# GpSimd in place of VectorE for the first head's softmax multiply in grouped and banded attention units of more than 512 columns

## The chip, the cores and the metric

The kernel runs on one core of a Trainium2 chip. Its engines are TensorE (PE, with its weight loads shown apart as PEld), VectorE (DVE), ScalarE (ACT), GpSimd (POOL) and SyncE (SP), each with its own instruction queue that it works off in order; they wait for each other through semaphores. The metric is the device time of one execution in microseconds. Before the change three runs gave 2583.05, 2585.65 and 2578.41 us, median 2583.05 us.

## The reference

Two blocks of two layers each work on 512 latent tokens (x) and 256 context tokens, model width 1024, everything in float32. The parts that matter here are the three attention stages:

```
# first block, layer 0 ("even"): 8 MLA heads, then 8 grouped heads on 2 key/value heads
def attend(q, k, v):                       # blocks of 128 queries
    s = einsum('bqgrd,bsgd->bgrqs', qi, k) * scale
    p = softmax(s, axis=-1)
    return einsum('bgrqs,bsgd->bqgrd', p, v)
# out = concat(mla, grouped) @ w_out; x = x + gate * out

# second block, layers 0 and 1 ("win0", "win1"): banded attention with a sink logit
s_loc = where(|qpos - kpos| <= 128, q k^T, -inf);  s_ctx = q kc^T
p = sink_softmax(concat([s_ctx, s_loc]), sink)     # e / (sum(e) + exp(sink - m))
a = p[ctx] vc + p[local] vs
# a is gated, joined with a Fourier mix and a short convolution, then @ w_out
```

Between these lie projections, a chunked mLSTM, gated feed-forward layers and norms. They are long chains of matrix products.

## The kernel before, in words

The program is one list of phases, and each engine runs through that list in order with its own code (the functions `_(eng)` below `@block.tensor`, `.scalar`, `.vector`, `.gpsimd`, `.sync`). There is no scheduler: the order on an engine is the order of the code, and `step(...)` turns a named event into a semaphore value that others wait for. A matrix product in float32 is made of three products of rounded halves (lines 1097 to 1099: HH·WH, HL·WH, HH·WL), so every activation is held as a high part HH and a low part HL.

An attention phase is a list of *units* (`attn_pairs`), 48 in "even". A unit is a pair of heads s = 0, 1 for one tile of 128 queries over L key columns. In "even" units 0 to 23 are MLA, units 24 to 47 are grouped (`split` is true): first 8 with L = 256, then 16 with L = 768. The banded units of "win0" and "win1" are `split` too: L is 256 or 512, and 640 for the two middle query tiles, which makes 8 units of 640 columns in each of the two stages. For unit u:

- PE computes the scores of both heads into two PSUM areas (line 1279; in banded units lines 1289 and 1291 add mask and sink). It waits until ScalarE has read the scores of the unit before out of the same area.
- DVE takes the negative row maximum (`negmax`, line 2206), ACT the exponential with its row sum l (line 1732), into a tile T in SBUF; there are four such tiles, so two units at a time.
- DVE takes 1/l (line 2222) and multiplies T by it in place (`scale`, line 2224), head by head.
- PE transposes the scaled T (`turn`, line 1317, waits for `scaled`), ACT copies the transposed halves out of PSUM (line 1742; every second unit DVE takes one of them, line 2215), and two units later PE multiplies by V (`pv`, line 1330).
- The output of two units is split into HH and HL by ACT and DVE (lines 1752, 2238), or, in banded units, gated by DVE (line 2234).

PE's order in a loop is scores(u+1), turn(u), pv of an earlier pair of units. DVE's order is the output of an earlier pair (every second unit), negmax(u+1) of both heads, its share of the copies, then reciprocal and multiply of unit u+1, head 0 and head 1.

GpSimd has few instructions. In "even" it makes, once the last MLA output is there, the high and low parts of the MLA output: for k = 0 to 3 a cast OTF to HH (line 2324) and a subtraction to HL (line 2326), marked `attended, k`. The output projection that follows the phase takes its eight k in order, and PE waits for `attended, k` ahead of the first product of each k. In "win0" and "win1" GpSimd does the same with OSG (lines 2335, 2337) after the last unit. Elsewhere it makes DH and DL in the feed-forward layers (lines 2350, 2352). SyncE loads weights through a ring.

Of the kernel before, what the change touches and what calls it, by code (L numbers as in the profile page):

```python
# [18 lines left out]
ALU = mybir.AluOpType  # L19
# [337 lines left out]
def build_program(nc, dram, step):  # L357
# [9 lines left out]
    def sb(name, shape, off, dt=F32):  # L367
        return nc.alloc_sbuf_tensor_at(name, shape, dt, offset=base + int(off * kb))
# [11 lines left out]
    T = [sb(f"T{i}", [P, TOK], 173 + 3 * i)[:, :] for i in range(6)]  # L380
# [8 lines left out]
    STAT = sb("STAT", [P, 64], rest + 0.0625)  # L389
# [101 lines left out]
    def modcol(blk):  # L491
        return [0, 96, 192, 240][blk]
# [9 lines left out]
    def attn_pairs(which):  # L502

        pairs_of = []

        def pair(**kw):
            kw["b"], kw["r"] = len(pairs_of) // 2, len(pairs_of) % 2
            kw["nt"] = kw["L"] // P
            kw["wide"] = kw["L"] + (kw["sink"] is not None)
            pairs_of.append(kw)  # L510

        if which == "even":
            for hp in range(HEADS // 2):
                for qt in range(6):
                    L = CTX if qt < 2 else TOK
                    pair(q=[MQ[:, 2 * hp + s, qt * P:qt * P + P] for s in range(2)], L=L, mask=None, sink=None, split=False,
                         k=[(0, L, [MK[:, 2 * hp + s, 0:L] for s in range(2)])], out=(hp, qt),
                         v=[[VM[:, i, (2 * hp + s) * 64:(2 * hp + s) * 64 + 64] for i in range(L // P)] for s in range(2)])
            for qt in range(6):
                L = CTX if qt < 2 else TOK  # L520
                for j in range(4):
                    pair(q=[GQ[64 * s:64 * s + 64, j, qt * P:qt * P + P] for s in range(2)], L=L, mask=None, sink=None, split=True,
                         k=[(0, L, [GK[64 * s:64 * s + 64, 0, 0:L] for s in range(2)])], out=(j, qt),
                         v=[[VG[:, i, 64 * s:64 * s + 64] for i in range(L // P)] for s in range(2)])
        else:
            l = int(which[3])
            t0 = 0 if l == 0 else CTX
            for qt in range(t0 // P, 6):
                beside = [i for i in (qt - 1, qt + 1) if 2 <= i < 6] if qt >= 2 else []
                own = [qt] if qt >= 2 else []  # L530
                tiles = beside + [0, 1] + own
                n = len(beside) * P
                ks, mask = [], None
                if own:
                    first = [1 if i < qt else 2 for i in beside]
                    mask = BAND[:, first[0]:first[-1] + 1, :]
                    ks.append((0, n, [SK[64 * s:64 * s + 64, 0, beside[0] * P:beside[-1] * P + P].rearrange("p (t x) -> p t x", x=P)[:, 0::2, :] for s in range(2)]))
                ks.append((n, CTX, [SK[64 * s:64 * s + 64, 0, 0:CTX] for s in range(2)]))
                if own:
                    ks.append((n + CTX, P, [SK[64 * s:64 * s + 64, 0, qt * P:qt * P + P] for s in range(2)]))  # L540
                for j in range(4):
                    c = l * HEADS + j
                    sinks = [SINKR[:, 3, c + 4 * s:c + 4 * s + 2] for s in range(2)]
                    pair(q=[SQT[64 * s:64 * s + 64, j, qt * P - t0:qt * P - t0 + P] for s in range(2)], k=ks, L=len(tiles) * P,
                         mask=mask, sink=sinks, split=True, out=(j, qt),
                         v=[[SV[:, i, 64 * s:64 * s + 64] for i in tiles] for s in range(2)])
        return pairs_of
# [9 lines left out]

    def evicted_by_vector(p, s, half):
        return p % 2 == 0 and s == 0 and half == 1

    def attn_pt(w, x, s, half):

        a, b = attn_half(x, half)
        return (PTE if w == "even" else PTW)[x["b"] % 2][:, a:b, 2 * s + x["r"], :]
# [31 lines left out]
    def fall(d):  # L596

        return HX[:, 6 + d, :]
# [814 lines left out]
    def _(eng):  # L1413
# [221 lines left out]
        for pi, p in enumerate(phases):  # L1635
# [78 lines left out]
            elif p[0] == "attn":  # L1714
# [45 lines left out]
                for u in range(n):  # L1760
                    if u >= 4 and u % 2 == 0:
                        out(u // 2 - 2)
                    evict(u, 0, 0)
                    if u + 1 < n:
                        exps(u + 1, 0)
                        exps(u + 1, 1)
                    if not evicted_by_vector(u, 0, 1):
                        evict(u, 0, 1)
                    evict(u, 1, 0)
                    evict(u, 1, 1)  # L1770
# [47 lines left out]
    def _(eng):  # L1818
        dve = Engine(eng, "dve_done", step)
        V = nc.vector  # L1820
# [262 lines left out]
        for pi, p in enumerate(phases):  # L2083
# [90 lines left out]
            elif p[0] == "norm":  # L2174
# [6 lines left out]
                for s in range(2):  # L2181
                    c = modcol(q["blk"]) + 2 * q["scale"] + s
# [15 lines left out]
            elif p[0] == "attn":  # L2198
                w = p[1]
                prs = attn_pairs(w)  # L2200
# [16 lines left out]
                def scale(p, s):  # L2217
                    x = prs[p]
                    st = 12 * (p % 4)
                    l, t = STAT[:, st + 6 + s:st + 7 + s], T[2 * (p % 2) + s][:, 0:x["L"]]  # L2220
                    dve.wait_ge(*step("exp", w, p, s))
                    V.reciprocal(STAT[:, st + 10 + s:st + 11 + s], l).then_inc(*dve.mark())
                    dve.wait_ge(*dve.own())
                    TS(t, t, STAT[:, st + 10 + s:st + 11 + s], None, ALU.mult).then_inc(*dve.mark("scaled", w, p, s))  # L2224

# [39 lines left out]
            elif p[0] == "fourier":  # L2265
                l = p[1]
# [3 lines left out]
                for f in range(2):  # L2270
                    pr = uses[0] % 2
                    uses[0] += 1
                    for s, at, size in ((0, 0, LAT), (1, LAT, CTX))[0:2 - l]:
                        h, c = size // 2, pairs[pr][:, at:at + size // 2 + 1]
# [12 lines left out]
            elif p[0] == "merge":  # L2287
                l = p[1]
# [5 lines left out]
            elif p[0] == "post":  # L2294

                l = p[1]
# [3 lines left out]
                for s in range(2):  # L2300
                    c = modcol(2 + l) + 2 * 16 + s
# [9 lines left out]
    @block.gpsimd  # L2311
    def _(eng):
        pool = Engine(eng, "pool_done", step)
        for p in phases:
            if p[0] == "attn":
                w = p[1]
                prs = attn_pairs(w)
                if w == "even":

                    last = max(i for i, x in enumerate(prs) if not x["split"])  # L2320
                    pool.wait_ge(*step("s", w, last, 1))
                    pool.wait_ge(*step("oread", w, prs[last]["b"]))
                    for k in range(4):
                        nc.gpsimd.tensor_copy(HH[:, k, :], OTF[:, k, :]).then_inc(*pool.mark())
                        pool.wait_ge(*pool.own())
                        nc.gpsimd.tensor_tensor(HL[:, k, :], OTF[:, k, :], HH[:, k, :].bitcast(F32), ALU.subtract).then_inc(*pool.mark("attended", k))
                else:

                    l = int(w[3])
                    t0 = 0 if l == 0 else CTX  # L2330
                    n = TOK - t0
                    pool.wait_ge(*step("gated", l))
                    pool.wait_ge(*step("pv", w, len(prs) // 2 - 1))
                    for k in range(4):
                        nc.gpsimd.tensor_copy(HH[:, k, t0:TOK], OSG[:, k, 0:n]).then_inc(*pool.mark())
                        pool.wait_ge(*pool.own())
                        nc.gpsimd.tensor_tensor(HL[:, k, t0:TOK], OSG[:, k, 0:n], HH[:, k, t0:TOK].bitcast(F32), ALU.subtract).then_inc(*pool.mark("merged", l, k))
            elif p[0] == "mlstm":
                for i in range(4):
                    for d in range(2):  # L2340
                        pool.wait_ge(*step("fallread", i, d))
                        nc.gpsimd.tensor_tensor(QA[:, i, d, :], LQ[:, i, :], fall(d), ALU.mult).then_inc(*pool.mark("qa", i, d))
            elif p[0] == "jobs":
                for j in p[1]:
                    if j.kind == "val":

                        i, n, at = j.more["i"], TOK - j.t0, j.more["at"]
                        pool.wait_ge(*step("val", j.layer, i))
                        pool.wait_ge(*pool.own())
                        nc.gpsimd.tensor_copy(DH[:, at, 0:n], T[2 + i % 2][:, 0:n]).then_inc(*pool.mark())  # L2350
                        pool.wait_ge(*pool.own())
                        nc.gpsimd.tensor_tensor(DL[:, at, 0:n], T[2 + i % 2][:, 0:n], DH[:, at, 0:n].bitcast(F32), ALU.subtract).then_inc(*pool.mark("hidr", j.layer, i))
                        pool.also("hid", j.layer, j.more["g"], at)
# [164 lines left out]
```

## Time and profile before

| | us |
|---|---|
| three timed runs | 2583.05, 2585.65, 2578.41 (median 2583.05) |
| the profiled execution: its span, first to last instruction | 2584.8 |
| the profiled execution's own time | not recorded apart from the span |
| PE busy in the span | 2457.2 (95%), weight loads 1967.1 (76%) |
| DVE busy | 1531.9 (59%) |
| ACT busy | 949.5 (37%) |
| POOL busy | 164.3 (6%) |
| the multiply at line 2224, all 176 | 93.0 |

The busy shares are means over very different stages. The "even" attention lies at about 289 to 501 us of the span, "win0" at 2083 to 2188 us and "win1" at 2433 to 2509 us. The timeline gives for each instruction its start, its duration, the engine, the line, what it writes and reads, and in brackets how long its engine had been idle before it and what ended that idle time. A line such as 1279 stands for both scores of a unit, since equal neighbours are merged.

### The profile page before, as it was taken

How to read it: one execution, taken by the hardware profiler on the slowest of the kernel's cores; microseconds unless marked ns; L12 is line 12 of the kernel's file. 1: busy time of each engine (PE TensorE's matmuls, PEld its weight loads, DVE VectorE, ACT ScalarE, POOL GpSimd, SP SyncE). 2: the span in 40 equal slices, each digit the busy share in tenths (PEclk: the TensorE clock that was granted, in tenths of full speed). 3: DMA queues.
4: the chain of work that ended last, by engine and by line, in shares of the span. 5: the costliest groups of instructions: out<-in, count | busy, mean ns of one | idle time of the engine just before them, and what ended most of it. 6: DMA issues, size and time to landing. Idle time of an engine off the chain costs nothing.

```text
span 2584.8 us, 33643 instructions
## 1 busy us (share of the span) xinstructions
PE 2457.2 (95%) x13742; PEld 1967.1 (76%) x13742; DVE 1531.9 (59%) x2431; ACT 949.5 (37%) x1718; POOL 164.3 (6%) x124
## 2 busy tenths in 40 slices
PE   6998899999999999999999889999999999989997
PEld 3875565688888888888886767887778867868775
DVE  4256667648776776665426588878762245363454
ACT  4355556523122121234234332322353145343352
POOL 0000001001101011100001011201100001000010
PEclk9999999999999999999999899999999979999999
DMA  6232100023333332312120144454322110112301
GB/s 239 90 127 88 39 1 1 9 90 106 125 128 105 132 112 95 104 58 74 58 82 1 66 149 169 148 171 152 123 69 66 66 62 1 50 43 84 115 1 65
DMA packets 67001, 223.61 MB, mean 87 GB/s; under 512 B 7328, under 2 KB 11040, under 8 KB 66208
## 3 DMA queue, kind: packets, MB, share of 16 engines
q1 hardware_dynamic: 63504, 211.51, 24.3%
q10 hardware_dynamic: 3344, 9.96, 1.1%
q8 instruction: 108, 1.77, 0.3%
q14 instruction: 45, 0.37, 0.0%
HBM read 219.34 MB, written 2.10 MB: 86 GB/s over the span
## 4 chain that ended last, share of the span: by engine, by line
PE 85%; DVE 8%; ACT 3%; DMA 3%; issue 1%; ACTq 0%; SPq 0%; DVEq 0%
PE pair L1097 21%; PE pair L1098 21%; PE pair L1099 21%; PE pair L1279 5%; PE side L1330 4%; PE pair L1317 3%; DMA RAW<-in_w 3%; DVE ACC L1979 1%; DVE T L1988 1%; PE side L1317 1%; DVE HL L1994 1%; PE pair L1123 1%; PE pair L1155 1%; DVE WL L1836 1%; PE pair L773 1%; PE pair L1377 1%
## 5 line engine op out<-in xcount | busy, mean ns | idle before, releaser
L1097 PE MATMUL pair<-HH,WH 128*128 128x512 f32 (+1 forms) x2496 | 882.0, 353 | 29.2 <-DVE HL L1994 22.9
L1098 PE MATMUL pair<-HL,WH 128*128 128x512 f32 (+1 forms) x2496 | 870.7, 349 | 0.0
L1099 PE MATMUL pair<-HH,WL 128*128 128x512 f32 (+1 forms) x2496 | 869.8, 348 | 0.0
L1429 ACT CAST WH<-RAW 128x1024 fp32r<-128x1024 f32 (+4 forms) x286 | 271.5, 949 | 875.4 <-DMA RAW<-in_w 872.5
L1836 DVE TENSOR_TENSOR WL<-RAW,WH 128x1024 fp32r<-128x1024 f32 (+4 forms) x286 | 314.2, 1099 | 459.6 <-ACT WH L1429 448.6
L1097 PEld LDWEIGHTS pair<-HH,WH 128*128 128x128 f32 x2496 | 477.2, 191 | 105.7 <-DVE HL L1994 30.3
L1099 PEld LDWEIGHTS pair<-HH,WL 128*128 128x128 f32 x2496 | 477.1, 191 | 60.2
L1098 PEld LDWEIGHTS pair<-HL,WH 128*128 128x128 f32 x2496 | 477.7, 191 | 59.3 <-issue 1.2
L1979 DVE SCALAR_TENSOR_TENSOR ACC<-MODW,CVF,ACC 128x512 f32<-128x512 f32 x364 | 324.9, 950 | 0.0
L1097 PE MATMUL pair<-DH,WH 128*128 128x512 f32 (+1 forms) x624 | 227.6, 365 | 4.7 <-DVE X L1905 3.7
L1098 PE MATMUL pair<-DL,WH 128*128 128x512 f32 (+1 forms) x624 | 220.3, 353 | 0.0
L1099 PE MATMUL pair<-DH,WL 128*128 128x512 f32 (+1 forms) x624 | 220.1, 353 | 0.0
L2206 DVE TENSOR_REDUCE STAT<-pair 128x1 f32<-128x768 f32 (+4 forms) x176 | 124.2, 736 | 77.1 <-PE pair L1279 76.0
L1097 PEld LDWEIGHTS pair<-DH,WH 128*128 128x128 f32 x624 | 118.6, 190 | 30.4 <-DVE X L1905 8.0
L1099 PEld LDWEIGHTS pair<-DH,WL 128*128 128x128 f32 x624 | 118.3, 190 | 16.7
L1098 PEld LDWEIGHTS pair<-DL,WH 128*128 128x128 f32 x624 | 118.6, 190 | 16.2
L1732 ACT ACTIVATE T<-pair,STAT 128x768 f32<-128x768 f32 (+4 forms) x176 | 126.0, 724 | 12.5 <-DVE STAT L2206 11.6
L1905 DVE SCALAR_TENSOR_TENSOR X<-pair,MOD,X 128x512 f32<-128x512 f32 x120 | 75.5, 657 | 62.8 <-PE pair L1099 62.8
L2350 POOL CAST DH<-T 128x768 fp32r<-128x768 f32 (+1 forms) x44 | 44.5, 1012 | 1058.6 <-DVE T L1899 900.7
L1870 DVE SCALAR_TENSOR_TENSOR T<-pair,PAR,T 128x255 f32<-128x255 f32 (+1 forms) x78 | 51.5, 661 | 77.8 <-ACT T L1495 59.0
L2224 DVE TENSOR_SCALAR T<-T,STAT 128x256 f32<-128x256 f32 (+3 forms) x176 | 93.0, 528 | 6.2
L1317 PE MATMUL pair<-CONST,T 128*128 128x128 f32 x506 | 93.3, 295 | 3.1 <-DVE T L2224 0.9
(317 smaller groups left out, 2518.5 us busy)
## 6 DMA issues: line engine op xcount, KB each, us to landing
RAW<-in_w SPq DMA_DIRECT2D x242, 512.0 KB, 3.5
MODW<-in_w SPq DMA_DIRECT2D x104, 512.0 KB, 4.4
RAW<-in_w SPq DMA_DIRECT2D x48, 384.0 KB, 3.1
RAW<-in_w SPq DMA_DIRECT2D x16, 256.0 KB, 2.6
DFL<-in_dft_lat ACTq DMA_DIRECT2D x4, 1024.0 KB, 7.9
X<-in_x ACTq DMA_DIRECT2D x8, 384.0 KB, 11.0
out_x<-X SPq DMA_DIRECT2D x8, 256.0 KB, 2.0
RAW<-in_w SPq DMA_DIRECT2D x8, 192.0 KB, 2.3
```

The lines of the kernel that those rows point to most:

```text
L1097: mm(out[0:j.m, c:e], wh[k], a, start=k == 0, stop=False)
L1098: mm(out[0:j.m, c:e], wh[k], b, start=False, stop=False)
L1099: ins = mm(out[0:j.m, c:e], wl[k], a, start=False, stop=k == j.k - 1)
L1279: last[s] = mm(pairs[s][:, a:b], x["q"][s], k[s], start=not masked, stop=True, tile_position=pos)
L1317: ins = nc.tensor.transpose(attn_turned(c)[:, (i - a) * P:(i - a) * P + P], T[2 * (p % 2) + s][:, i * P:i * P + P], IDENT)
L1330: ins = mm(out[64 * s:64 * s + 64, :], x["v"][s][i], pt, start=i == 0, stop=i == x["nt"] - 1, tile_position=(0, 64 * s))
L1429: nc.scalar.copy(WH[:, j.n % NRING, 0:c], RAW[:, j.n % NRING, 0:c]).then_inc(*act.mark("hi", j.n))
L1732: A(T[2 * (p % 2) + s][:, 0:x["wide"]], pairs[s][:, 0:x["wide"]], AF.Exp, bias=STAT[:, st + 2 + s:st + 3 + s], accum_out=STAT[:, st + 6 + ...
L1836: TT(WL[:, j.n % NRING, 0:c], RAW[:, j.n % NRING, 0:c], WH[:, j.n % NRING, 0:c].bitcast(F32), ALU.subtract).then_inc(*dve.mark("lo", j.n))
L1979: STT(acc, w, c, acc, ALU.mult, ALU.add).then_inc(*dve.mark("msum", j.b, k, v))
L2206: V.tensor_reduce(nm, pairs[s][:, 0:x["wide"]], AX, ALU.max, negate=True).then_inc(*dve.mark("nmax", w, p, s))
L2224: TS(t, t, STAT[:, st + 10 + s:st + 11 + s], None, ALU.mult).then_inc(*dve.mark("scaled", w, p, s))
```

## The change

In units that are `split` and have L > 512, head 0's multiply by 1/l moves from VectorE to GpSimd. VectorE still takes the reciprocal, now with a named mark on which GpSimd waits; GpSimd's multiply gives the mark `scaled` on which PE waits. These are 16 grouped units of 768 columns and 16 banded units of 640, one instruction in each. On GpSimd's queue the new loop stands first in its attention branch, ahead of the wait and of the eight instructions that make HH and HL from the attention output.

```diff
+    def scaled_by_pool(x, s):
+        return x["split"] and x["L"] > 512 and s == 0
...
                     dve.wait_ge(*step("exp", w, p, s))
-                    V.reciprocal(STAT[:, st + 10 + s:st + 11 + s], l).then_inc(*dve.mark())
+                    V.reciprocal(STAT[:, st + 10 + s:st + 11 + s], l).then_inc(*dve.mark("reciprocal", w, p, s))
+                    if scaled_by_pool(x, s):
+                        return
                     dve.wait_ge(*dve.own())
                     TS(t, t, STAT[:, st + 10 + s:st + 11 + s], None, ALU.mult).then_inc(*dve.mark("scaled", w, p, s))
...
             if p[0] == "attn":
                 w = p[1]
                 prs = attn_pairs(w)
+                for p, x in enumerate(prs):
+                    for s in range(2):
+                        if scaled_by_pool(x, s):
+                            t, c = T[2 * (p % 2) + s][:, 0:x["L"]], 12 * (p % 4) + 10 + s
+                            pool.wait_ge(*step("reciprocal", w, p, s))
+                            nc.gpsimd.tensor_scalar(t, t, STAT[:, c:c + 1], None, ALU.mult).then_inc(*pool.mark("scaled", w, p, s))
                 if w == "even":
```

VectorE's queue in two grouped units of 768 columns, before (T_57 to T_60 are the four tiles T, even names and odd names by unit and head; STAT holds maxima, sums and reciprocals):

```order
L2222 RECIPROCAL STAT<-STAT 128x1
L2224 TENSOR_SCALAR T_57<-T_57,STAT 128x768
L2222 RECIPROCAL STAT<-STAT 128x1
L2224 TENSOR_SCALAR T_58<-T_58,STAT 128x768
L2238 TENSOR_TENSOR HL<-side,HH 128x2x128
L2206 TENSOR_REDUCE STAT<-pair 128x1 x2
L2215 COPY PTE_87<-side 128x3x128
L2222 RECIPROCAL STAT<-STAT 128x1
L2224 TENSOR_SCALAR T_59<-T_59,STAT 128x768
L2222 RECIPROCAL STAT<-STAT 128x1
L2224 TENSOR_SCALAR T_60<-T_60,STAT 128x768
```

The same two units on VectorE now:

```order
L2225 RECIPROCAL STAT<-STAT 128x1 x2
L2229 TENSOR_SCALAR T_58<-T_58,STAT 128x768
L2243 TENSOR_TENSOR HL<-side,HH 128x2x128
L2209 TENSOR_REDUCE STAT<-pair 128x1 x2
L2218 COPY PTE_87<-side 128x3x128
L2225 RECIPROCAL STAT<-STAT 128x1 x2
L2229 TENSOR_SCALAR T_60<-T_60,STAT 128x768
```

The multiplies of T_57 and T_59 are gone, so the two reciprocals of a unit stand side by side; nothing else on this engine changes its place.

GpSimd's queue at the attention phase "even", before (OTF is the MLA output, ISA an instruction without a tile):

```order
L2311 UNCONDITIONAL_BRANCH
L2324 CAST HH<-OTF 128x768
L2326 ISA
L2326 TENSOR_TENSOR HL<-OTF,HH 128x768
L2324 CAST HH<-OTF 128x768
```

The same place now, from the last two of the sixteen multiplies on (the ISA instruction stands ahead of the first of them):

```order
L2328 TENSOR_SCALAR T_57<-T_57,STAT 128x768
L2328 TENSOR_SCALAR T_59<-T_59,STAT 128x768
L2335 CAST HH<-OTF 128x768
L2337 TENSOR_TENSOR HL<-OTF,HH 128x768
L2335 CAST HH<-OTF 128x768
```

The eight instructions on OTF, which were GpSimd's first work in the program, now stand behind all sixteen multiplies of the grouped units.

## Rows read from the trace of the kernel before

**Rows 1.** The page, part 4: shares of the chain that ended last.

```profile
PE 85%; DVE 8%; ACT 3%; DMA 3%; issue 1%; ACTq 0%; SPq 0%; DVEq 0%
```

**Rows 2.** Timeline of a grouped unit of 768 columns: start, us, engine, instruction, [idle].

```profile
452.00 0.16 DVE L2222 RECIPROCAL STAT<-STAT 128x1 f32<-128x1 f32 x1 [0.19 <-ACT T L1732]
...
452.94 1.56 PE L1279 MATMUL pair<-GK,GQ 64*128 64x512 f32 x8
453.08 0.62 DVE L2224 TENSOR_SCALAR T<-T,STAT 128x768 f32<-128x768 f32 x1
...
454.29 0.42 DVE L2238 TENSOR_TENSOR HL<-side,HH 128x256 fp32r<-128x256 f32 x1 [0.58 <-ACT HH L1752]
...
454.43 0.55 PE L1317 MATMUL side<-CONST,T 128*128 128x128 f32 x3
454.63 1.81 DVE L2206 TENSOR_REDUCE STAT<-pair 128x1 f32<-128x768 f32 x2
...
456.50 0.89 ACT L1732 ACTIVATE T<-pair,STAT 128x768 f32<-128x768 f32 x1
...
457.48 1.61 PE L1279 MATMUL pair<-GK,GQ 64*128 64x512 f32 x8
```

**Rows 3.** Timeline of a banded unit of 640 columns, VectorE.

```profile
2135.04 0.16 DVE L2222 RECIPROCAL STAT<-STAT 128x1 f32<-128x1 f32 x1 [0.22 <-ACT T L1732]
...
2137.54 1.56 DVE L2206 TENSOR_REDUCE STAT<-pair 128x1 f32<-128x641 f32 x2 [0.64 <-PE pair L1279]
```

**Rows 4.** Timeline where GpSimd's copies lie beside grouped units of 256 columns.

```profile
407.36 0.35 DVE L2224 TENSOR_SCALAR T<-T,STAT 128x256 f32<-128x256 f32 x1
...
407.95 0.70 PE L1279 MATMUL pair<-GK,GQ 64*128 64x256 f32 x4
408.07 0.38 ACT L1754 ACTIVATE OTF<-side 128x256 f32<-128x256 f32 x1 [0.44 <-PE side L1330]
...
408.59 0.82 POOL L2324 CAST HH<-OTF 128x768 fp32r<-128x768 f32 x1 [408.15 <-ACT OTF L1754]
...
409.49 1.81 POOL L2326 TENSOR_TENSOR HL<-OTF,HH 128x768 fp32r<-128x768 f32 x1
...
409.94 1.51 DVE L2224 TENSOR_SCALAR T<-T,STAT 128x256 f32<-128x256 f32 x1
...
410.12 0.79 PE L1279 MATMUL pair<-GK,GQ 64*128 64x256 f32 x4
...
421.38 2.01 PE L1279 MATMUL pair<-GK,GQ 64*128 64x512 f32 x8
```

**Rows 5.** GpSimd's groups by line and shape: count, busy us, mean ns, idle.

```profile
L2352 POOL TENSOR_TENSOR DL<-T,DH 128x768 fp32r<-128x768 f32 x22 | 46.7, 2121 | 1.8
...
L2337 POOL TENSOR_TENSOR HL<-OSG,HH 128x768 fp32r<-128x768 f32 x4 | 7.2, 1808 | 0.3
...
L2335 POOL CAST HH<-OSG 128x768 fp32r<-128x768 f32 x4 | 3.3, 822 | 325.6 <-DVE OSG L2234 325.6
```

**Rows 6.** Timeline around the end of "even" and the start of the output projection.

```profile
493.26 0.15 DVE L2222 RECIPROCAL STAT<-STAT 128x1 f32<-128x1 f32 x1
...
500.92 0.50 PE L1097 MATMUL pair<-HH,WH 128*128 128x512 f32 x1
...
502.57 1.23 DVE L1836 TENSOR_TENSOR WL<-RAW,WH 128x1024 fp32r<-128x1024 f32 x1 [0.71 <-ACT WH L1429]
...
503.11 0.39 PE L1097 MATMUL pair<-HH,WH 128*128 128x512 f32 x1
```

**Rows 7.** Timeline of PE: two of its longer waits.

```profile
239.18 1.53 PE L1123 MATMUL pair<-T,CONST 128*128 128x512 f32 x4 [2.06 <-ACT T L1488]
...
575.50 0.39 PE L1097 MATMUL pair<-HH,WH 128*128 128x256 f32 x1 [2.41 <-DVE HL L1994]
```

**Rows 8.** Stretches behind these waits: us, PE, PEld, DVE, ACT, POOL, granted clock, DMA, GB/s.

```profile
239.20:241.00 1.80, 1.80 (x6) 1.19 (x7) 0.43 (x1) 0.58 (x2) 0.00 (x0) 1.00 0.03 9
...
577.00:580.00 3.00, 3.00 (x17) 3.00 (x16) 2.93 (x5) 1.45 (x2) 0.00 (x0) 0.53 0.00 0
```

## The prediction

> **What bounds the kernel now.** I read the chain that ended last, then the timeline of the attention stages, where the change lies, then GpSimd's groups, and last the place where the moved instructions are waited for. The chain is PE for 85% and DVE for 8% [rows 1]; so time that DVE is spared counts only where PE waits for DVE. The reader should see in the timeline of a grouped unit that this is not so at line 2224 [rows 2]. The period of a unit is 457.48 - 452.94 = 4.54 us, from scores to scores. It is filled by a closed loop: PE's scores at 452.94, DVE's row maxima from 454.63, the two exponentials of which the second runs from 456.50 to 457.39, and with their end the next scores at 457.48, since these go into the PSUM areas that the exponentials read. Reciprocal and multiply are a branch of this loop: the multiplies end at 453.08 + 0.62 = 453.70, PE's transposes take their result at 454.43, and DVE then sits idle for 0.58 us until 454.29. In a banded unit DVE sits idle for 0.64 us before its maxima [rows 3]. Both heads' multiplies are on time already; what they cost is hidden.
>
> **The change part by part.**
>
> Removed from DVE: 16 multiplies of 768 columns at 0.62 us [rows 2], 9.9 us, and 16 of 640 columns at less. All of it lies in the branch with slack, so it gives 0. It could shorten the loop only if the maxima waited for DVE's multiplies, and both idle times above say that they wait for other engines.
>
> Added on GpSimd: 32 multiplies. The trace has no such instruction there, so I bound it. From below: the cast of 768 columns, one input and one output like the multiply, 0.82 us. From above: the subtraction with two inputs, 1.81 us, or 2.12 us beside a busy DVE [rows 5]. I take 0.90, near the cast, because the operand count is what tells these rows apart.
>
> Added as a wait: GpSimd waits for the reciprocal. From ACT's end at 408.07 + 0.38 = 408.45 to GpSimd's start at 408.59 it was 0.14 us [rows 4]. In the grouped unit the multiply on GpSimd then runs from 452.16 + 0.14 = 452.30 to 453.20. Behind it on GpSimd's queue stand the next multiplies, one every 4.54 us, and behind the last the eight copies. PE waits for it at 454.43, so 1.2 us are left. Head 0 is ready later than before, and nothing waits for it.
>
> DVE's own multiply of head 1 now runs beside GpSimd's. What this does is in the trace: the multiply of 256 columns takes 0.35 us alone and took 1.51 when it was issued at 409.94, during GpSimd's subtraction; it ended at 411.45, 0.15 after the subtraction's end at 411.30 [rows 4]. So DVE stood still until GpSimd had finished, and some 0.20 us of its fixed part had passed in the meantime. With 768 columns 0.62 - 0.20 = 0.42 would be left: head 1 is ready at 453.20 + 0.42 = 453.62, against 453.70 before. The limit for GpSimd's price follows: 454.29 - 0.42 - 452.30 = 1.57 us, from which on DVE's next instruction is late. In the banded unit GpSimd starts at 2135.04 + 0.16 + 0.14 = 2135.34; with some 0.35 us left of head 1's multiply and an output instruction of 0.42 on DVE, 2137.54 - 0.77 - 2135.34 = 1.43 us are free for an instruction of 640 columns. At 0.90 both stages give 0; at 1.81 the grouped units lose up to 16 x 0.24 = 3.8 us and the banded ones (1.81 x 640/768 = 1.51) up to 16 x 0.08 = 1.3, bound above. Below zero I allow nothing, since no loop runs through the removed multiply.
>
> The Trainium skill (SBUF — State Buffer, "Who interferes with whom") says that a VectorE instruction in a mode with two ports and a GpSimd instruction block each other for the whole instruction, whichever is issued second. By that rule the limit is the 1.57 us worked out above; if the two only shared the port, it would be PE's need at 454.43, about 2.0 us, and the slower rival below would start later. The 1.51 us row agrees with the rule.
>
> Moved: GpSimd's eight copies of the MLA output. This is where I expect time to change, in two places of opposite sign.
>
> First, they no longer lie beside the grouped units of 256 columns. There they hold up DVE's multiplies as shown, and PE and ACT with them: the four units from 410.12 to 421.38 take 11.26 us, while the unit before, from 407.95 to 410.12, takes 2.17 [rows 4]. Four at 2.17 would be 8.68: a gain of at most 2.6 us. If two of the four pay for their output subtraction, 0.42 each [rows 2], it is 1.7. I take 2.1.
>
> Second, they are late. GpSimd's last multiply starts at 493.26 + 0.15 + 0.14 = 493.55 and ends at 494.45 [rows 6]. A cast and subtraction take 409.49 - 408.59 + 1.81 = 2.71 us [rows 4], so k = 0 is ready at 497.2, k = 1 at 499.9, k = 2 at 502.6, k = 3 at 505.3, seen by PE at 505.4. PE starts the output projection at 500.92 and needs k = 3 at 503.11 [rows 6], the fourth of eight steps of about 0.73. PE loses 2.3 us there. With GpSimd's multiply at 0.82 and no other losses it would be 2.2. Above: DVE makes the low half of a weight from two SBUF inputs at 502.57 [rows 6], and a subtraction on GpSimd beside such work takes 2.12, not 1.81 [rows 5]; with each of the last instructions so delayed I get 3.2. I take 2.6. This also swallows a delay of the last unit (head 0 at 494.45 instead of 493.41 + 0.62 = 494.03), since PE would only come earlier to the same wait. Nothing else covers it: after this phase PE is the chain again [rows 1].
>
> The wait has a second price. After a PE wait of 2.06 us the granted clock stayed at 1.00; after one of 2.41 us it was 0.53 in the stretch from 577 to 580, near the lower of its two levels, 1.2 of 2.4 GHz, before it came back [rows 7, 8]. That stretch loses 3.0 x 0.47 = 1.4 us. The new wait is as long as these two, so I take half, 0.7, and keep 0 and 1.4.
>
> The sum: 2.6 + 0.7 - 2.1 = +1.2 us, from -0.4 (2.2 - 2.6) to +2.9 (3.2 + 1.4 - 1.7). On the profiled execution with its span of 2584.8 this is 2586.0. That span lies 1.75 above the median of the three runs, 2583.05, inside their spread; set on the median the forecast is 2584.3. A difference of 0.3%, 7.7 us, is about what a measurement of this kernel can tell from none, so I forecast no visible change.
>
> **Rivals.**
>
> *GpSimd's multiply is slow, and the loops wait for it (slower).* Place: DVE's multiply of head 1, held until GpSimd ends, and with it the maxima behind it on DVE's queue. At 2.12 us the grouped units lose 16 x (2.12 - 1.57) = 8.8; the banded ones, at 1.77 each, up to 16 x (1.77 - 1.43) = 5.4, the copies come 1.2 later: some 14 more than the forecast, about 2598. It decides from about 1.9 us per 768 columns on. For it: even a row of 2.12 us exists for this width [rows 5], and a scalar per partition has to be fetched. Against it: those rows have two wide inputs, the multiply has one. Chance 0.08.
>
> *The first multiply on GpSimd waits for its code (slower, but not visibly).* In the order the ISA instruction now stands ahead of the first multiply. Before, it stood between the first cast and the first subtraction, and these lie at 408.59 + 0.82 = 409.41 and 409.49, 0.08 apart [rows 4], which prices it at nothing. A pause of a whole unit, 4.54 us [rows 2], less the 1.2 of slack, would add 3.3: 2587.6. Chance 0.05. The Trainium skill (GPSIMD Engine Reference, "Instruction dispatch") gives about 6 us for the first call of a newly loaded kernel; the estimate from that would be 6 - 1.2, near +5. The 0.08 us does not agree with it.
>
> *The late copies are hidden (a little faster).* If GpSimd is quicker than I think or PE comes later to k = 3, only the gain at the units of 256 columns is left: -2.1 to -2.6, about 2580.7. For it: k = 0 and 1 are in time and k = 2 misses by a few tenths. Against it: k = 3 misses by 2.3 with the undisturbed rows. Chance 0.07.
>
> The forecast has the remaining 0.80.
>
> **How the numbers follow.** The forecast and the two small rivals lie between 2580.4 and 2588; the three runs before lie 4.6 below and 2.6 above their median, and I allow the same around these. That gives 2578 to 2591, which leaves out the slow rival. Faster by over 0.3% (under 2575.3) needs the hidden copies and a lucky measurement: 0.04. Slower by over 0.3% (over 2590.8): the slow rival, 0.08, and a little of the others, 0.10 together. The same: 0.86.
>
> **What would show it.** GpSimd's multiplies should stand at about 0.9 us for 768 columns, each starting 0.14 after the reciprocal; DVE's multiply of head 1 should look longer or equal, and end at GpSimd's end plus some 0.4. The period of grouped units should stay at 4.54. The units of 256 columns should run at 2.2 to 2.4 us with multiplies of 0.35. At the fourth step of the first output projection PE should wait 2 to 3 us for GpSimd's subtraction, with a possible stretch at the lower clock behind it. I am wrong if the period of the grouped or banded units changes by more than 0.1 us, if PE does not wait at that step, or if the time leaves the range.

## The result, and the profile after

Twenty runs of the changed kernel have a median of 2587.37 us (2577.33 to 2590.66), twenty of the kernel before 2582.30 us (2575.79 to 2590.32). The ratio is 1.0023 with a 95% interval of 1.0014 to 1.0031: the change costs 3.6 to 8.0 us. The forecast was 2584.3, that is +1.2, within 2578 to 2591. The time lies in the range, and "within 0.3%" holds for the ratio, but the cost is some four times the forecast's.

The two profiled executions say the opposite at first sight: the span is 2580.7 us after and 2584.8 before. Single executions of either kernel spread over 13 to 15 us, and the spread goes with TensorE's granted clock: the fastest of the twenty runs of the changed kernel, 2577.33 us, had 0.982 on the mean, the slowest, 2590.66 us, 0.977. Part of that lies in places that the change does not touch. The stretch from 2105 to 2125 us, in which GpSimd has no work in either kernel, shows it (us, busy times of PE, PEld, DVE, ACT, POOL, granted clock, DMA share, GB/s), first before, then after:

```profile
2105.00:2125.00 20.00, 20.00 (x94) 12.92 (x94) 10.12 (x29) 7.73 (x31) 0.00 (x0) 0.56 0.01 2
```

```profile
2105.00:2125.00 20.00, 19.12 (x130) 12.55 (x130) 13.32 (x37) 10.74 (x39) 0.00 (x0) 0.90 0.01 2
```

The clock there is 0.56 in one and 0.90 in the other. So I do not compare spans. I compare the stage that the change touches, piece by piece, from starts that the timelines give. The chain of the changed kernel now has GpSimd in it:

```profile
PE 82%; DVE 9%; ACT 4%; DMA 2%; POOL 1%; issue 1%; SPq 0%; ACTq 0%; DVEq 0%; POOLq 0%
```

GpSimd's groups after the change (count, busy us, mean ns, idle) answer to [rows 5]:

```profile
L2328 POOL TENSOR_SCALAR T<-T,STAT 128x768 f32<-128x768 f32 x16 | 35.3, 2204 | 458.5 <-DVE STAT L2225 458.5
...
L2328 POOL TENSOR_SCALAR T<-T,STAT 128x640 f32<-128x640 f32 x16 | 30.2, 1885 | 559.6 <-DVE STAT L2225 559.6
...
L2337 POOL TENSOR_TENSOR HL<-OTF,HH 128x768 fp32r<-128x768 f32 x4 | 8.1, 2032 | 0.3
```

The multiply of 768 columns takes 2.20 us, that of 640 columns 1.89. The last row is the subtraction of the moved copies, 2.03 on the mean where its like took 1.81 [rows 5].

A grouped unit of 768 columns after the change, timeline, answering to [rows 2]:

```profile
454.29 0.15 DVE L2225 RECIPROCAL STAT<-STAT 128x1 f32<-128x1 f32 x1
454.54 2.20 POOL L2328 TENSOR_SCALAR T<-T,STAT 128x768 f32<-128x768 f32 x1 [2.64 <-DVE STAT L2225]
...
455.04 1.56 PE L1282 MATMUL pair<-GK,GQ 64*128 64x512 f32 x8
455.18 0.67 DVE L2229 TENSOR_SCALAR T<-T,STAT 128x768 f32<-128x768 f32 x1
...
456.63 1.82 DVE L2209 TENSOR_REDUCE STAT<-pair 128x1 f32<-128x768 f32 x2 [0.78 <-PE pair L1282]
...
456.79 0.88 PE L1320 MATMUL pair<-CONST,T 128*128 128x128 f32 x6 [0.20 <-POOL T L2328]
...
459.85 1.56 PE L1282 MATMUL pair<-GK,GQ 64*128 64x512 f32 x8
```

GpSimd ends at 454.54 + 2.20 = 456.74 and PE, idle for 0.20 us, starts its transposes at 456.79. The period is 459.85 - 455.04 = 4.81 us, where [rows 2] has 4.54. From the fifth of the fifteen periods on this is so in every second unit; the others, in which DVE makes no copy ahead of the reciprocal, keep 4.54 (of the first four, three grow by some 0.13). The unit of [rows 2] is one without the copy. In the kernel before, the unit behind it has the copy, and there the reciprocal comes later:

```profile
456.36 0.55 DVE L2215 COPY PTE<-pair 128x384 f32<-128x384 f32 x1
...
456.82 0.15 DVE L2222 RECIPROCAL STAT<-STAT 128x1 f32<-128x1 f32 x1
...
459.02 0.87 PE L1317 MATMUL pair<-CONST,T 128*128 128x128 f32 x6
```

From the reciprocal's end to PE's transposes it is 459.02 - 456.97 = 2.05 us here, and 454.43 - 452.16 = 2.27 us in the unit of [rows 2]. GpSimd starts 0.10 after the reciprocal (454.54 behind 454.44), so 1.95 and 2.17 us are left for its multiply. A multiply of 2.20 is late by a quarter of a microsecond in the one kind of unit and by next to nothing in the other. DVE's multiply at 455.18 lies wholly inside GpSimd's and takes 0.67 us.

A banded unit after the change, answering to [rows 3]:

```profile
2130.51 1.89 POOL L2328 TENSOR_SCALAR T<-T,STAT 128x640 f32<-128x640 f32 x1 [266.78 <-DVE STAT L2225]
...
2131.22 0.55 DVE L2229 TENSOR_SCALAR T<-T,STAT 128x640 f32<-128x640 f32 x1
...
2132.74 1.56 DVE L2209 TENSOR_REDUCE STAT<-pair 128x1 f32<-128x641 f32 x2 [0.64 <-PE pair L1282]
```

Here nothing is late: DVE still sits idle for 0.64 us before its maxima, as before.

The grouped units of 256 columns without GpSimd beside them, answering to [rows 4]:

```profile
408.77 0.79 PE L1282 MATMUL pair<-GK,GQ 64*128 64x256 f32 x4
...
409.05 0.35 DVE L2229 TENSOR_SCALAR T<-T,STAT 128x256 f32<-128x256 f32 x1
...
418.10 2.00 PE L1282 MATMUL pair<-GK,GQ 64*128 64x512 f32 x8
```

The multiply takes 0.35 us, and the four units take 418.10 - 408.77 = 9.33 us, 11.26 before.

The end of the attention stage and the start of the output projection, answering to [rows 6]:

```profile
491.95 2.21 POOL L2328 TENSOR_SCALAR T<-T,STAT 128x768 f32<-128x768 f32 x1 [2.64 <-DVE STAT L2225]
...
494.21 0.55 PE L1320 MATMUL side<-CONST,T 128*128 128x128 f32 x3 [1.69 <-POOL T L2328]
...
501.00 0.50 PE L1100 MATMUL pair<-HH,WH 128*128 128x512 f32 x1
...
502.67 1.35 DVE L1839 TENSOR_TENSOR WL<-RAW,WH 128x1024 fp32r<-128x1024 f32 x1 [0.72 <-ACT WH L1432]
...
503.02 2.66 POOL L2337 TENSOR_TENSOR HL<-OTF,HH 128x768 fp32r<-128x768 f32 x1
...
505.74 0.50 PE L1100 MATMUL pair<-HH,WH 128*128 128x512 f32 x1 [2.37 <-POOL HL L2337]
```

PE waits 1.69 us for GpSimd's last multiply before the last transposes, and 2.37 us at the fourth step of the projection for the last subtraction, which took 2.66 us beside DVE's split of a weight at 502.67.

The sums below use five starts in each trace: the scores of the fourth unit before the first of 768 columns (410.12 before, 408.77 after), those of the first unit of 768 columns (421.38, 418.10), those of the last unit (489.38, 487.91), the first product of the projection (500.92, 501.00), and DVE's first use of a finished projection block (509.59, 512.35).

| piece, us | before | after | difference |
|---|---|---|---|
| four units of 256 columns | 11.26 | 9.33 | -1.93 |
| fifteen periods of 768 columns | 68.00 | 69.81 | +1.81 |
| last unit to the projection | 11.54 | 13.09 | +1.55 |
| first block of the projection | 8.67 | 11.35 | +2.68 |
| together | 99.47 | 103.58 | +4.11 |

+4.11 lies inside the measured 3.6 to 8.0.

### The profile page after: what moved, and what is told of

It reads as the page before. It is cut to its first block, busy times and chain, and to the rows that moved or that the text cites. A ratio compares the mean times of both kernels' runs of the same rounds, so it can differ in the third digit from the quotient of the medians.

```text
span 2580.7 us, 33659 instructions
## 1 busy us (share of the span) xinstructions
PE 2447.5 (95%) x13742; PEld 1958.5 (76%) x13742; DVE 1511.6 (59%) x2399; ACT 949.4 (37%) x1718; POOL 230.5 (9%) x156
## 4 chain that ended last, share of the span: by engine, by line
PE 82%; DVE 9%; ACT 4%; DMA 2%; POOL 1%; issue 1%; SPq 0%; ACTq 0%; DVEq 0%; POOLq 0%
PE pair L1100 21%; PE pair L1101 21%; PE pair L1102 21%; PE pair L1282 4%; PE side L1333 3%; DMA RAW<-in_w 2%; PE pair L1320 2%; DVE ACC L1982 1%; DVE T L1991 1%; DVE HL L1997 1%; PE side L1320 1%; ACT T L1735 1%; PE pair L1126 1%; PE pair L1158 1%; DVE WL L1839 1%; POOL T L2328 1%
## 5 line engine op out<-in xcount | busy, mean ns | idle before, releaser
L2328 POOL TENSOR_SCALAR T<-T,STAT 128x768 f32<-128x768 f32 (+1 forms) x32 | 65.4, 2045 | 1018.1 <-DVE STAT L2225 1018.1
```

Of the source, the lines that this page charges most:

```text
L2328: nc.gpsimd.tensor_scalar(t, t, STAT[:, c:c + 1], None, ALU.mult).then_inc(*pool.mark("scaled", w, p, s))
```

## The experiments

Each was timed against the kernel before on the same chip. The table has the same four pieces for each, as differences from the kernel before, their sum, and the ratio measured. The texts that follow say what each run was to tell.

| kernel | 256 | 768 | last | projection | sum, us | ratio (95%) |
|---|---|---|---|---|---|---|
| the change | -1.93 | +1.81 | +1.55 | +2.68 | +4.1 | 1.0023 (1.0014 to 1.0031) |
| copies first | 0.00 | +1.80 | +1.55 | -0.01 | +3.3 | 1.0016 (1.0004 to 1.0028) |
| banded only | 0.00 | +0.04 | 0.00 | -0.02 | 0.0 | 0.9998 (0.9986 to 1.0010) |
| late copies only | -1.92 | +0.02 | +0.01 | +4.93 | +3.0 | 1.0017 (1.0005 to 1.0029) |
| copies in slots | -1.92 | +0.02 | 0.00 | -0.02 | -1.9 | 0.9991 (0.9979 to 1.0004) |
| the same again | -1.92 | +0.03 | 0.00 | -0.02 | -1.9 | 0.9987 (0.9976 to 0.9998) |
| product of two tensors | -1.93 | -0.01 | +0.89 | +5.84 | +4.8 | 1.0014 (1.0004 to 1.0024) |
| constant | -1.93 | +1.10 | +1.47 | +2.66 | +3.3 | 1.0021 (1.0011 to 1.0030) |
| second head | -1.93 | +1.09 | +1.49 | +5.23 | +5.9 | 1.0015 (1.0004 to 1.0025) |
| projection's order | -1.92 | +1.82 | +1.55 | +0.02 | +1.5 | 1.0001 (0.9988 to 1.0013) |
| order and product | -1.92 | +0.03 | +0.89 | +0.33 | -0.7 | 0.9992 (0.9980 to 1.0003) |

Every sum of pieces lies inside the interval of its ratio (0.0001 is 0.26 us). The intervals are 4 to 7 us wide, so they bear a sum out only roughly and do not tell kernels apart whose sums lie a few microseconds from each other. The sums come from one execution each; where an edit leaves a piece alone, it comes out within 0.05 us of the kernel that it was taken from. Three sums hold time in which TensorE's clock was low behind the wait in the projection: 1.5 us for late copies only, 2.9 for the product of two tensors and 1.6 for the second head (below).

**Copies first.** The eight copies stand ahead of the multiplies on GpSimd's queue, where they were before the change:

```diff
+                    for k in range(4): ...   # cast and subtraction, attended k
                     for p, x in enumerate(prs):
                         for s in range(2):
                             if scaled_by_pool(x, s): ...
-                    for k in range(4): ...
```

> The changed kernel, but on GpSimd's queue in the first attention stage the eight copies of the MLA output stand ahead of the sixteen multiplies, where they were before the change. Theory A (the time is a sum of four pieces: -1.9 us at the grouped units of 256 columns that are freed of the copies, +1.8 us in the loop of the 768-column units because every second one waits for GpSimd's 2.20 us multiply, +1.5 us at the last unit, +2.5 us at the output projection that waits for the late copies; nothing in the banded stages): here the units of 256 columns are slow again (four periods of about 11.2 us together), periods of 768-column units alternate between 4.54 and 4.81 us, no wait for GpSimd in the output projection; +3.4 us against the kernel before, 0.13%. Rival B (the late copies are the whole loss): no difference from the kernel before.

Measured: ratio 1.0016, the units of 256 columns at 11.26 us again, no wait in the projection, the other two pieces as in the change. The late copies are not the whole loss; GpSimd's multiply alone costs 3.3 us.

**Banded only.**

```diff
-        return x["split"] and x["L"] > 512 and s == 0
+        return x["split"] and x["L"] == 640 and s == 0
```

> GpSimd multiplies only in the 16 banded units of 640 columns; the first attention stage is as before the change. Theory A: the period of the banded units stays at 4.34 us and the time at that of the kernel before (0.0 us, within the interval), although GpSimd takes 1.89 us for each, because PE comes to the transposes later than that. Rival C (GpSimd's instruction holds VectorE up and the loss lies in both kinds of stages): VectorE's multiply of the second head gets longer than 0.55 us there, and the time is 1 to 2.5 us above that of the kernel before.

Measured: ratio 0.9998. VectorE's multiply beside GpSimd's stays at 0.55 us. The sixteen moved multiplies of the banded stages cost and give nothing that can be seen.

**Late copies only.** The kernel before, no multiply moved:

```diff
                     pool.wait_ge(*step("oread", w, prs[last]["b"]))
+                    pool.wait_ge(*step("scaled", w, len(prs) - 1, 0))
```

> The kernel before with one wait more: GpSimd's eight copies of the MLA output start only when VectorE has scaled the first head of the last grouped unit. No multiply moves to GpSimd. Theory A: -1.9 us at the units of 256 columns, copies from about 494.2 us of the span on, the last of them at about 505.7, so PE waits some 2.5 us at the fourth step of the output projection; together +0.6 us, not told apart from the kernel before. Rival B (the late copies are the whole loss of the change): +3 to +5 us. A fall of the granted clock behind the wait would add 1.4 us in the executions that show it.

Measured: ratio 1.0017, +3.0 us in the pieces, more than the +0.6 expected, though both pieces that should be zero are. PE's waiting product in the timeline, and the stretch behind it with the granted clock in the third column from the right:

```profile
503.06 0.80 PE L1097 MATMUL pair<-HH,WH 128*128 128x512 f32 x1 [2.67 <-POOL HL L2327]
```

```profile
503.00:506.00 3.00, 2.94 (x7) 2.36 (x8) 0.00 (x0) 0.00 (x0) 0.01 (x1) 0.50 0.00 0
```

The wait was 2.67 us and the clock behind it 0.50. From this product to DVE's first use of the block, at 511.15, it took 8.09 us; in the changed kernel, whose clock stayed at 1.00 behind its wait of 2.37, it took 512.35 - 505.74 = 6.61. So this execution paid 1.5 us for the clock. It also paid more for the wait than I had put down: the last cast took 1.82 us beside DVE's weight split, where one alone takes 0.82, and the first 1.24 beside a multiply. By its time alone this run is what rival B said (+3 to +5). Copies first, with no late copies and a ratio of 1.0016, and the pieces tell against B.

**Copies in slots.** The kernel before, with the four pairs of copies held until DVE has done a unit's second multiply:

```diff
                     for k in range(4):
+                        pool.wait_ge(*step("scaled", w, 36 + k, 1))
                         nc.gpsimd.tensor_copy(HH[:, k, :], OTF[:, k, :])...
```

> The kernel before, with each of the four pairs of cast and subtraction on GpSimd held until VectorE has scaled the second head of one of the grouped units 36 to 39. There VectorE does maxima from PSUM and no multiply for about 2.9 to 3.3 us, and a pair takes 2.7. Theory A: units of 256 columns at 2.2 to 2.6 us each, periods of the 768-column units at 4.54 as before, no wait in the output projection: -1.9 us against the kernel before. Rival D (the gain at the units of 256 columns is given back wherever the copies lie): no difference, and VectorE's multiplies in units 37 to 40 are drawn out over 0.62 us.

> The kernel with the copies in slots once more (no multiply on GpSimd, a cast and subtraction behind the second head's multiply of units 36 to 39), since its interval held both a gain and none. Theory A: -1.9 to -2.3 us against the kernel before, ratio 0.9991; rival D: 1.000. In its trace the four freed units take 9.3 us and not 11.3, and no period of a 768-column unit is longer than before.

Measured: 0.9991 (0.9979 to 1.0004, which holds 1) and, the same kernel again, 0.9987 (0.9976 to 0.9998): 0.5 to 6.2 us faster than the kernel before, the only interval here that lies wholly below 1. The timeline of the second shows why nothing is given back:

```profile
440.05 0.62 DVE L2224 TENSOR_SCALAR T<-T,STAT 128x768 f32<-128x768 f32 x1
...
440.83 0.82 POOL L2325 CAST HH<-OTF 128x768 fp32r<-128x768 f32 x1 [440.39 <-DVE T L2224]
...
441.74 1.82 POOL L2327 TENSOR_TENSOR HL<-OTF,HH 128x768 fp32r<-128x768 f32 x1
...
443.98 0.62 DVE L2224 TENSOR_SCALAR T<-T,STAT 128x768 f32<-128x768 f32 x1
```

Cast and subtraction fill 440.83 to 443.56 and lie between DVE's multiplies at 440.05 and 443.98, which keep their 0.62 us. The other three pairs lie so too, and no multiply of DVE in the whole trace takes over 0.62. What the change gained came from the copies' place, not from the multiply: late copies only, with no multiply moved, has the same -1.92.

**Product of two tensors, constant, second head.** Three kernels on the price of GpSimd's multiply and on what it does to VectorE:

```diff
-  nc.gpsimd.tensor_scalar(t, t, STAT[:, c:c + 1], None, ALU.mult)
+  nc.gpsimd.tensor_tensor(t, t, STAT[:, c:c + 1].to_broadcast([P, x["L"]]), ALU.mult)   # product
+  nc.gpsimd.tensor_scalar(t, t, 0.5, None, ALU.mult)                                    # constant
...
-        return x["split"] and x["L"] > 512 and s == 0
+        return x["split"] and x["L"] > 512 and s == 1                                   # second head
```

> The changed kernel, with GpSimd's multiply written as a product of two tensors, the second being 1/l spread over the columns. It asks whether the 2.20 us of the changed kernel belong to this form, and whether VectorE stands still beside it. By the subtraction with two inputs GpSimd should take 1.81 us for 768 columns, so PE no longer waits 0.20 us in every second unit. Theory L (any GpSimd instruction holds VectorE's multiply until it ends): VectorE's second multiply is drawn out to 1.2 us and more and ends 0.42 after GpSimd's, the maxima come 0.2 late, periods near 4.75 in all units, about +4 us against the kernel before. Theory M (only some GpSimd instructions do, and the product is like the multiply of the changed kernel): VectorE's multiply stays at 0.62 to 0.67, all periods at 4.54, about +2 us.

> The changed kernel, with GpSimd multiplying by the constant 0.5 and not by 1/l; the normalization of those 32 first heads is left out. Theory P (the scalar that is read per partition makes the price): 0.8 to 0.9 us for 768 columns as for the cast, periods of 4.54 us, the last copies 1.3 us earlier, PE's wait in the output projection near 1.1 to 1.5 us; about +0.5 us against the kernel before. Theory Q (this instruction is slow on GpSimd whatever its scalar): 2.20 us, and the time of the changed kernel, about +4 to +5 us.

> The changed kernel with the roles of the heads exchanged: GpSimd multiplies the second head of the same units, VectorE the first. No multiply of VectorE then runs beside GpSimd's. If the 2.20 us held time in which GpSimd waited for VectorE, it is shorter here; if they are its own (theory A), it is 2.20 us again. Theory A for the time: GpSimd starts 0.8 us later in the unit, so PE waits for it in every unit before the second head's transposes, some 0.5 us each; grouped periods near 5.0 to 5.1 us, the banded ones 0.1 to 0.3 longer too; +8 to +13 us against the kernel before.

GpSimd's groups, in this order (count, busy us, mean ns, idle):

```profile
L2328 POOL TENSOR_TENSOR T<-T,STAT 128x768 f32<-128x768 f32 x16 | 23.5, 1466 | 466.5 <-DVE STAT L2225 466.5
```

```profile
L2328 POOL TENSOR_SCALAR T<-T 128x768 f32<-128x768 f32 x16 | 34.1, 2129 | 457.3 <-DVE STAT L2225 457.3
```

```profile
L2328 POOL TENSOR_SCALAR T<-T,STAT 128x768 f32<-128x768 f32 x16 | 35.3, 2206 | 455.8 <-DVE STAT L2225 455.8
```

The product with two inputs is the cheapest, 1.47 us, where 1.81 was expected; the multiply by a scalar costs 2.20 with the scalar per partition, 2.13 with a constant, and 2.21 where no VectorE multiply runs beside it. So it is the instruction's own price in this form: theory P is wrong, and so is any account by which GpSimd waits for VectorE's multiply. The prices order the loop's loss: 1.47, 2.13 and 2.20 us cost the fifteen periods -0.01, 1.10 and 1.81. The timeline of a unit with the product of two tensors shows the other side:

```profile
452.51 1.47 POOL L2328 TENSOR_TENSOR T<-T,STAT 128x768 f32<-128x768 f32 x1 [3.34 <-DVE STAT L2225]
...
453.17 1.22 DVE L2229 TENSOR_SCALAR T<-T,STAT 128x768 f32<-128x768 f32 x1
...
454.53 1.82 DVE L2209 TENSOR_REDUCE STAT<-pair 128x1 f32<-128x768 f32 x2
```

VectorE's multiply, issued at 453.17, took 1.22 us and ended at 454.39, 0.41 after GpSimd's end at 453.98. Here it does stand still until GpSimd is done, as theory L has it, but the periods stay at 4.54, where L expected 4.75: 1.47 is under the limit of 1.57. With the second head on GpSimd, VectorE's next work beside the multiply is the maxima:

```profile
452.19 2.21 POOL L2328 TENSOR_SCALAR T<-T,STAT 128x768 f32<-128x768 f32 x1 [2.50 <-DVE STAT L2225]
...
453.49 0.88 PE L1320 MATMUL pair<-CONST,T 128*128 128x128 f32 x6
453.59 1.82 DVE L2209 TENSOR_REDUCE STAT<-pair 128x1 f32<-128x768 f32 x2 [1.49 <-PE pair L1282]
...
454.45 0.55 PE L1320 MATMUL side<-CONST,T 128*128 128x128 f32 x3
```

The fifteen periods grew by 1.09 in all; I had expected some 0.5 in every unit, 8 to 13 us together, and measured a ratio of 1.0015, at most 6.5 us. PE reaches the second head's transposes later than I reckoned: those of the first head last until 453.49 + 0.88 = 454.37, GpSimd ends at 454.40, and the second head's follow at 454.45.

In the table two of these kernels have over 5 us in the projection. Their clock fell to 0.50 behind waits of 2.55 and 2.67 us; it stayed at 1.00 behind the constant's 2.39. From the waiting product to DVE's first use of the block they took 9.47 and 8.21 us, 2.9 and 1.6 more than the changed kernel's 6.61. Without its 2.9 the sum of the product of two tensors is +1.9, near theory M's +2, although VectorE did stand still, which M had denied.

**The projection's order.** The changed kernel, and the one with the product, with the k of the output projection in another order:

```diff
+  order = (0, 1, 4, 5, 6, 7, 2, 3) if "att_w_out" == j.src else range(j.k)
-  for k in ks or range(j.k):
+  for k in ks or order:
...
-      ..., stop=k == j.k - 1)
+      ..., stop=k == order[-1])
```

> The changed kernel, with the output projection of the first attention stage taking its eight k in the order 0, 1, 4, 5, 6, 7, 2, 3, so that GpSimd's last two pairs of copies are needed some 2.7 us later. Theory A (four pieces: -1.9 us at the units of 256 columns, +1.8 in the loop of the 768-column units, +1.5 at the last unit, +2.5 to 2.7 for PE's wait in the output projection): the wait of 2.37 us disappears or falls under 0.3 us, no stretch at the lower clock follows, and the other three pieces stay; +1.4 us against the kernel before, not told apart from it. Rival (PE's wait only moves to another k, or the loss lies elsewhere): +4 to +5 us as in the changed kernel.

> The same order of the projection's k, and GpSimd's multiply as a product of two tensors (1.47 us for 768 columns). Theory A: -1.9 us at the units of 256 columns, 0 in the loop, +0.9 at the last unit, no wait in the projection: -1.0 us against the kernel before. If moving the multiply to GpSimd gained anything by itself, the time would be below that of the kernel with the copies in slots, -1.9 to -3.4 us.

Measured: 1.0001 and 0.9992. In the first of the two the wait is gone: GpSimd's last subtraction runs from 500.81 to 503.51 while PE works on k = 4 to 7 and 2, and PE comes to k = 3 at 503.69:

```profile
500.81 2.70 POOL L2338 TENSOR_TENSOR HL<-OTF,HH 128x768 fp32r<-128x768 f32 x1
```

The pieces are +0.02 in the projection and unchanged elsewhere, +1.5 against +1.4 expected. The interval of the ratio, up to 1.0013, ends just below that of the change, from 1.0014. Of the cost of the change about 2.7 us thus hang on one order of eight products. With the product as well the sum is -0.7: the loop costs 0.03, but the last unit still 0.89, and at k = 3 PE still waits a little, +0.33. By the pieces it does not get below the copies in slots, -1.9 (the ratios, 0.9992 and 0.9987, do not tell the two apart), so GpSimd's multiply gains nothing even where the loop hides its price.

## Why the prediction was right or wrong

*DVE's relief gives nothing: right.* The fifteen periods got no shorter in any kernel with the multiply on GpSimd (-0.01 us at the least). PE, DVE's maxima and ACT's exponentials set the loop.

*The price of GpSimd's multiply: wrong, and this is the step that failed.* "I take 0.90, near the cast, because the operand count is what tells these rows apart." It was 2.20, outside the bounds of 0.82 and 2.12 too. The product with two inputs is cheaper than the scalar form with one, 1.47 against 2.20, so operand count orders nothing here. Of the sum, +1.81 in the loop, which I had at 0, and part of the end of the stage hang on it.

*The limit of 1.57 us: wrong for this instruction.* It assumed that DVE's multiply stands still while GpSimd works, from the rows where GpSimd cast and subtracted. Beside the scalar multiply DVE took 0.62 to 0.67 us. What counted was PE's need of the transposes' input. The prediction gave it as about 2.0 us (454.43 - 452.30 is 2.13), from a unit without a copy ahead of the reciprocal, where 2.20 cost next to nothing. The loss came from the units with the copy, where 1.95 us are left and which the prediction did not read.

The rule of the Trainium skill (SBUF — State Buffer, "Who interferes with whom") that I set beside this limit fits the subtraction, and the product of two tensors, beside which DVE took 1.22 us; for the scalar multiply the measurement says otherwise, 0.62 to 0.67.

*The slow rival: the price nearly right, 2.12, and the cost wrong, some 14 us* (15.4 with the 1.2 of its later copies). It too held DVE's multiply until GpSimd's end; without the standstill the loop cost 1.81, and the banded units nothing.

*The banded units: right, by luck.* At 1.89 us they were over my limit of 1.43, and nothing was late; the limit did not apply.

*The gain at the units of 256 columns: right.* 2.1 forecast, 1.93 measured.

*The late copies: right in place, too small in size.* PE waited at the fourth step, as said, 2.37 us, and the last subtraction took 2.66 beside DVE's weight split, where the other three took 1.81 to 1.83. Last unit and projection together cost 1.55 + 2.68 = 4.23 against 2.6. The prediction let the later wait swallow the delay of the last unit, and in the sum it does: what PE waits before the last transposes it does not wait again in the projection, and the end of the copies decides the sum. That end came 503.02 + 2.66 - 487.91 = 17.77 us after the scores of the last unit, where the prediction had 505.3 - 489.38 = 15.92. Of these 1.85 us 1.31 are the price again, 2.21 for 0.90, and 0.84 the drawn out subtraction, for which the forecast had put some 0.3 on top of its 2.3; an earlier start and shorter copies took 0.3 off.

*The clock behind the wait: right as a possibility.* It fell in three of the profiled executions of the experiments, and not in that of the changed kernel, where the term of 0.7 was thus nothing. Where it fell it took 1.5, 1.6 and 2.9 us, more than the bound of 1.4. In how many of the twenty runs of the changed kernel it fell stays open. It may be what lies between +4.1 and the measured median difference of 5.1, which is not shown.

*The first multiply waiting for its code: wrong.* The configuring instruction of that line ran at the program's start, twice (duration in ns behind the colon, then the starts of the first and the last in us), and the first multiply started 0.11 us after its reciprocal's end at 421.90 and took 2.20 us, like the others:

```profile
L2328 POOLq MODIFY_POOL_CONFIG  x2: 11/11/11, 0.7 to 0.8; - x2
```

```profile
422.01 2.20 POOL L2328 TENSOR_SCALAR T<-T,STAT 128x768 f32<-128x768 f32 x1 [421.58 <-DVE STAT L2225]
```

*The late copies hidden: wrong for the change as it is.* Once the projection's order is changed they are hidden, +0.02, but the loop and the last unit still cost 1.82 + 1.55.

Piece by piece the forecast had -2.1, 0 and +2.6, and 0.7 for the clock; the trace has -1.93, +1.81 and +4.23, and nothing for the clock. Of the 3.6 us by which the three pieces together are off, 1.8 in the loop and 1.3 behind it hang on the price of GpSimd's multiply. The places were named but for one, the units with a copy ahead of the reciprocal. By its own sign, a period of the grouped units that changes by more than 0.1 us, the prediction was wrong there, 4.81 for 4.54, though the time lay inside its range. That it did was in part luck: at the price that was measured, the prediction's own steps, with the standstill, would have given the slow rival, which the range left out. The range is also narrower below than its own rule makes it, since 2580.4 - 4.6 is 2575.8 and not 2578; nothing hangs on that here.

## What to carry to other kernels

Work moved off an engine that waits anyway gained nothing here, and whatever stood behind the new place on the receiving queue is moved too: ask of each queue what comes last on it and who needs that first. Price an instruction on another engine by that instruction, not by one with as many operands; where no trace has it, let the bounds reach well beyond the nearest rows. Before moving arithmetic to take pressure off an engine, look for copies of the other engine that hold it up; putting them into gaps gave what gain there was here, 1.9 us in the trace.

## What was not expected of the hardware

On GpSimd a multiply by a scalar took 2.20 us for 128 x 768 and 1.89 for 128 x 640 in float32, a product of two tensors with the scalar spread over the columns 1.47 and 1.25. The scalar form left VectorE's multiply of 768 columns at 0.62 to 0.67 us; the product held it until its own end, 0.79 us on the mean over all 48 of VectorE's multiplies of that width, of which 16 ran beside GpSimd, against 0.62. Why the one form holds VectorE up and the other does not stays open.
